# A transformer block on eight cores: one input transfer in two pieces, one norm pass in two pieces, and one projection placed ahead of the last pair of matmul groups

## The chip, the cores and the metric

The kernel runs on one Trainium2 chip, on all 8 cores. Each core runs the same program on its own sequence (the batch has 8), and the cores don't talk to one another. The metric is the device time of the slowest core, in microseconds (us); the time quoted for a kernel is the median of several executions. Each core has TensorE (PE, matmuls), VectorE (DVE), ScalarE (ACT, activation functions, which have to load a table when the kind of function changes), GpSimd (POOL) and SyncE (SP, used here for transfers). Each engine works through its own list in order; semaphores tie the lists together.

## The reference, cut to what matters

```python
h = rmsnorm(x, norm1_w)                      # x: 2048 tokens x 1024
proj = h @ w_in
q, k, v, conv_in, gate_logits = split(proj)  # q, k, v: 3 groups x 8 heads x 64
q = partial_rope(rmsnorm(q, q_norm_w), cos, sin)
k = partial_rope(rmsnorm(k, k_norm_w), cos, sin)
for g, (window, dilation) in enumerate(((128, 1), (512, 4), (2048, 16))):
    o_g, lse_g = dilated_window_attention(q[g], k[g], v[g], dilation, ...)
attn = softmax-over-groups(lse) weighted sum of o_g
y_a = attn @ w_o_attn
a, b = split(conv_in)
u = a * sigmoid(b)
y_b = silu(layernorm(depthwise_conv(u))) @ w_pw_conv
x = x + (g_a * y_a + g_b * y_b) @ w_out      # g_a, g_b: sigmoid gates of h
h2 = rmsnorm(x, norm2_w)
x = x + (silu(gt) * up) @ w_ffn_out          # gt, up: split(h2 @ w_ffn_in)
```

## The kernel before, in words

The program of a core has these stages, one after the other on TensorE: the first norm together with the conv input projection; the attention over 50 entries; the gates and the depthwise convolution; the merge and the output projection; the feed-forward part. The change lies in the first stage and in the step from it to the attention.

**First stage.** The 2048 tokens stand in four blocks b of 512, and x is held with channels in partitions, so that a block is a tile of 128 partitions x 8 chunks x 512 tokens (2 MB, float32). For each block:

- SyncE (`sync`) brings x's block from HBM. Block 0 comes in two transfers of 1 MB (semaphores `x0a` and `x0`), block 1 in one of 2 MB (`x1`), started once the first conv weights `uw0` are in, block 2 and 3 in one each behind it (`x2`, which waits for `uw2`, and `x3`). GpSimd's queue brings the weights `w_u` in four transfers (`uw0` to `uw3`) at the same time, then the mask constants and the weights of q, k and v of attention group 0 (`w_a`, three transfers), which wait for `x2`.
- ScalarE squares the block in four passes of two chunks each (`squares(b)`), TensorE adds the squares over the partitions with eight matmuls against ones (`n1_sums(b)`, two per pass), and ScalarE makes the reciprocal root of the sum with a Ln and an Exp (`root(b)`).
- VectorE multiplies the eight chunks by norm weight and root (`norm1(b)`, eight passes, L846), which gives `hT`, the operand of every later projection. Each pass adds one to the semaphore `n1_h`.
- TensorE then does four pairs of matmul groups, one pair per cc: eight matmuls for a and eight for b of `conv_in`, into two of six PSUM banks in rotation. The pair's number is u = 4b + cc. In the pair of cc = 0 the matmuls of a and b alternate, and each step kc waits for its chunk of `hT` (L301, L302); in the others b goes first and then a (L302, L305). Pair u waits until VectorE has done the product of pair u - 3, whose banks it takes. ScalarE makes the sigmoid of b (L642), VectorE the product a * sigmoid(b) (L867).

The lists are written by hand. On TensorE `n1_sums(b + 1)` stands ahead of pair cc = 2 of block 0 and ahead of pair cc = 1 of blocks 1 and 2 (`SS_AT = (2, 1, 1)`). On ScalarE `squares` and `root` of the next block stand right behind the sigmoid of pair 0 for block 1, and of pairs 3 and 7 for blocks 2 and 3. On VectorE all eight passes of `norm1(b + 1)` stand behind the product of the pair cc = `SS_AT[b]` - 1: behind products 1, 4 and 8. Behind product 12 stands `tables()`, which builds the rotary tables.

**The step to the attention.** The attention goes over 50 entries n (a group and a tile of 128 tokens). For each, TensorE projects q, k and v of the tile, 8 matmuls of 512 columns each (`project`, L314; entry 0's q is two tiles of 64 rows, 16 matmuls, L316), into banks 0, 1 and 2. q's way is: square on ScalarE (L734), sum per head on VectorE (`head_sums`, L914), Ln and Exp on ScalarE (`rms`, L652 and L654), scale on VectorE (`scaled`, L921, which frees the bank), rotary on GpSimd (`rope`, L1150 to L1153), transposition on TensorE (L433), and copy to `qT` on VectorE (L934). k goes the same way, v is copied by ScalarE. Scores, exponential, mask and the weighing of v of an entry come two turns of the loop later. The loop on TensorE starts at n = -1 with q of entry 0; turn 0 has k of entry 0, q of entry 1 and the transposition of q of entry 0; turn 1 has k of entry 1, v of entry 0, q of entry 2. From turn 2 on scores and weighing fill in as well. Ahead of its first rotary GpSimd fills three value tiles with ones (`v_one`, L1140), once all 16 products are done.

Of the kernel before, what the change touches and what calls it, by code (L numbers as in the profile page):

```python
# [8 lines left out]
ALU = mybir.AluOpType  # L9
AF = mybir.ActivationFunctionType  # L10
AX = mybir.AxisListType
# [64 lines left out]
def build_program():  # L76
# [158 lines left out]
    def sync(e):  # L235
# [5 lines left out]
        e.dma_start(out=xr[1], in_=x_d[1]).then_inc(sem("x1"), 16)  # L241
# [32 lines left out]
    def tensor(e):  # L274
# [9 lines left out]


        e.wait_ge(sem("ones"), 1)
        n1_sums(0)
        for b in range(NT):
            for cc in range(4):
                u = 4 * b + cc  # L290
                if b < 3 and cc == SS_AT[b]:
                    n1_sums(b + 1)
                if b == 0:
                    e.wait_ge(sem("uw%d" % cc), 16)
# [13 lines left out]

        def project(bank, w, keys, n):
            parts = tiles_of(n, keys)  # L310
            for kc in range(8):
                for r0, rows, toks in parts:
                    if rows == 128:
                        mm = e.matmul(psb[bank], lhsT=hT[:, kc, toks], rhs=w[:, kc, :], start=(kc == 0), stop=(kc == 7))  # L314
                    else:
                        mm = e.matmul(psb[bank][r0:r0 + 64, :], lhsT=hT[:, kc, toks], rhs=w[:, kc, :], start=(kc == 0),  # L316
                                      stop=(kc == 7), tile_position=(0, r0))
            return mm
# [55 lines left out]
        for n in range(-1, NE + 2):  # L374
# [227 lines left out]
    def scalar(e):  # L602
        def squares(b):
            for j in range(4):
                if j == 0:
                    e.wait_ge(sem("x0a" if b == 0 else "x%d" % b), 16)
                if b == 0 and j == 2:
                    e.wait_ge(sem("x0"), 16)
                if b >= 1:
                    e.wait_ge(sem("n1_mm"), 4 * (b - 1) + j + 1)  # L610
                e.activation(out=sqx[:, 2 * j:2 * j + 2, :], in_=xr[b % 3][:, 2 * j:2 * j + 2, :], func=AF.Square).then_inc(sem("n1_sq"), 1)

        def root(b):
# [7 lines left out]
            e.activation(out=rs1[b % 2], in_=rs1[b % 2], func=AF.Exp, scale=-0.5).then_inc(sem("n1_rstd"), 1)  # L621

# [10 lines left out]
        for b in range(NT):  # L633
# [3 lines left out]
            for cc in range(4):  # L637
# [56 lines left out]
        for n in range(-1, NE + 2):  # L694
# [33 lines left out]
            if 0 <= n + 1 < NE:  # L728
                e.wait_ge(sem("q_mm"), n + 2)
                if n + 1 >= 1:  # L730
                    e.wait_ge(sem("red_q"), n + 1)
                if n + 1 == 0:
                    e.wait_ge(sem("n1_h"), 32)
                e.activation(out=sq_q, in_=psb[0], func=AF.Square).then_inc(sem("sq_q"), 1)  # L734
# [69 lines left out]
    def vector(e):  # L804
# [35 lines left out]
        def norm1(b):  # L840
            e.wait_ge(sem("n1_rstd"), b + 1)
            e.wait_ge(sem("x%d" % b), 16)
            if b == 0:
                e.wait_ge(sem("x0a"), 16)
            for c in range(8):
# [16 lines left out]
        norm1(0)  # L862
        for b in range(NT):
            for cc in range(4):
# [6 lines left out]
                if b < 3 and cc == SS_AT[b] - 1:  # L871
                    norm1(b + 1)
# [37 lines left out]
        def head_sums(i, sq, ss, sqsem, lnsem, rdsem):  # L910
            e.wait_ge(sem(sqsem), i + 1)
            if i >= 2:
                e.wait_ge(sem(lnsem), i - 1)
            e.tensor_reduce(out=ss[i % 2], in_=sq.rearrange("p (h c) -> p h c", h=8), axis=AX.X, op=ALU.add).then_inc(sem(rdsem), 1)  # L914

# [8 lines left out]
        for n in range(0, NE + 3):  # L924
# [15 lines left out]
            if 0 <= n < NE:  # L940
# [470 lines left out]
```

## Time and profile before

| what | value |
|---|---|
| median of 3 runs | 1178.94 us (1178.9 to 1179.22) |
| profiled execution, its own time | 1178.55 us |
| its span, slowest core (0) | 1177.0 us |
| spans of the 8 cores | 1172.7 to 1177.0 us |
| TensorE busy | 1117.8 us, 95% of the span |
| VectorE, ScalarE, GpSimd busy | 54%, 36%, 32% |

The profile is taken on one execution. Its times are counted from the span's start of a core. "Idle before" an instruction, with what released it, shows which engine waited for which. The busy end of a matmul is modelled and lies some 0.17 us behind the moment at which the next could start; where it matters the text counts from start to start. TensorE's granted clock stands at one of two levels, 1.2 or 2.4 GHz: a matmul of 512 columns starts 0.43 us after the last at the lower and 0.216 us after it at the upper one.

### The profile page before, as it was taken

Reading aid. Unit: us, or ns where it says so; the run is one execution under the profiler, and the core shown is the slowest. Engines: PE = TensorE matmul, PEld = TensorE weight load, DVE = VectorE, ACT = ScalarE, POOL = GpSimd, SP = SyncE. Lnnn points to the kernel's source line nnn. Section 1 sums busy time; section 2 is a strip of 40 time slices with the busy share of each in tenths; the row PEclk is TensorE's granted clock in tenths of the full one; section 3 lists DMA queues with packets and bytes.
Section 4 is the critical chain, followed back from the end, with each engine's and each line's share of the span. In section 5 each row is a group of like instructions: output and inputs, shape, how many; then the busy total and the mean of one; then the engine's idle time right before and its main releaser. Section 6 shows DMA issues by size and latency. Waiting matters only on the chain.

```text
span 1177.0 us, 19687 instructions; the slowest of 8 cores (1172.7 to 1177.0 us)
## 1 busy us (share of the span) xinstructions
PE 1117.8 (95%) x6219; PEld 552.8 (47%) x6336; DVE 635.1 (54%) x870; ACT 429.2 (36%) x742; POOL 374.8 (32%) x515
## 2 busy tenths in 40 slices
PE   4898999899989998988999999999999999999998
PEld 1343555555556664543444444444444444444443
DVE  5454777788888997479245775121332122332134
ACT  3634666566656886455412223111001111001100
POOL 1004766666664887341045544000000000000000
PEclk9999999999999999998999999999999999999999
DMA  8933140600020003213762237833101233000025
GB/s 196 235 57 50 18 80 2 108 2 2 2 46 2 2 2 51 35 19 55 122 127 72 72 100 124 134 65 54 28 1 27 54 62 56 1 1 1 1 90 197
DMA packets 39540, 69.17 MB, mean 59 GB/s; under 512 B 19984, under 2 KB 20624, under 8 KB 37136
## 3 DMA queue, kind: packets, MB, share of 16 engines
q0 software_dynamic: 11808, 38.34, 19.3%
q1 hardware_dynamic: 27632, 29.56, 9.0%
q8 instruction: 55, 0.90, 0.3%
q14 instruction: 45, 0.37, 0.1%
HBM read 93.64 MB, written 8.39 MB: 87 GB/s over the span
## 4 chain that ended last, share of the span: by engine, by line
PE 89%; DMA 2%; issue 2%; ACT 2%; DVE 2%; POOL 2%; ACTq 0%; SPq 0%; DVEq 0%; POOLq 0%
PE ps_all L314 20%; PE ps_all L580 13%; PE ps_all L596 13%; PE ps_all L575 13%; PE ps_all L370 9%; PE ps_all L548 4%; PE ps_all L358 3%; PE ps_all L515 2%; PE ps_all L521 2%; DMA arena<-xb 2%; PE ps_all L333 1%; PE ps_all L302 1%; PE ps_all L316 1%; PE ps_all L433 1%; DVE arena L846 1%
## 5 line engine op out<-in xcount | busy, mean ns | idle before, releaser
L314 PE MATMUL ps_all<-arena 128*128 128x512 bf16 x1063 | 255.2, 383 | 5.8 <-DVE arena L921 2.6
L1083 DVE TENSOR_TENSOR arena<-ps_all,arena 128x512 bf16<-128x512 f32 x88 | 60.8, 691 | 235.4 <-PE ps_all L580 235.4
L801 ACT ACTIVATE arena<-ps_all 128x512 f32<-128x512 f32 x88 | 52.5, 597 | 356.6 <-PE ps_all L575 356.5
L314 PEld LDWEIGHTS ps_all<-arena 128*128 128x128 bf16 x1112 | 123.7, 120 | 101.0 <-issue 15.5
L580 PE MATMUL ps_all<-arena 128*128 128x512 bf16 x690 | 165.1, 379 | 0.7
L575 PE MATMUL ps_all<-arena 128*128 128x512 bf16 x690 | 164.8, 379 | 0.9 <-issue 0.2
L596 PE MATMUL ps_all<-arena 128*128 128x512 bf16 x690 | 151.7, 379 | 0.7
L370 PE MATMUL ps_all<-arena 128*128 128x512 bf16 x471 | 108.0, 389 | 7.3 <-ACT arena L757 6.6
L1105 DVE TENSOR_TENSOR arena<-ps_all,arena 128x512 f32<-128x512 f32 x96 | 66.4, 692 | 85.7 <-PE ps_all L596 85.7
L575 PEld LDWEIGHTS ps_all<-arena 128*128 128x128 bf16 x704 | 68.9, 98 | 83.4 <-issue 0.9
L596 PEld LDWEIGHTS ps_all<-arena 128*128 128x128 bf16 x704 | 68.9, 98 | 83.1
L580 PEld LDWEIGHTS ps_all<-arena 128*128 128x128 bf16 x704 | 68.9, 98 | 83.0
L1260 POOL DMA_DIRECT2D arena<-w_fi x22 | 11.9, 543 | 254.8 <-PE ps_all L580 254.2
L1150 POOL TENSOR_TENSOR arena<-arena 128x128 f32<-128x128 bf16 x98 | 55.3, 564 | 98.6 <-DVE arena L921 95.7
L370 PEld LDWEIGHTS ps_all<-arena 128*128 128x128 bf16 x480 | 47.8, 100 | 66.6 <-issue 13.2
L921 DVE TENSOR_TENSOR arena<-ps_all,arena 128x512 bf16<-128x512 f32 x98 | 67.6, 690 | 19.6 <-ACT arena L654 19.6
L914 DVE TENSOR_REDUCE arena<-arena 128x8 f32<-128x512 bf16 x98 | 66.7, 680 | 14.6 <-ACT arena L704 13.3
L664 ACT ACTIVATE arena<-ps_all 128x1024 bf16<-128x1024 f32 x64 | 65.3, 1021 | 9.3 <-PE ps_all L333 8.0
L1114 POOL TENSOR_TENSOR arena<-arena,cm_sb 128x1024 bf16<-128x1024 bf16 x32 | 68.0, 2126 | 0.0
L757 ACT ACTIVATE arena<-ps_all,vecs_sb 128x512 bf16<-128x512 f32 x64 | 43.2, 687 | 58.1 <-PE ps_all L370 51.3
L548 PE MATMUL ps_all<-arena 128*128 128x512 bf16 x250 | 56.2, 379 | 2.9 <-DVE arena L1058 1.9
L652 ACT ACTIVATE arena<-arena,cf_sb 128x8 f32<-128x8 f32 x98 | 29.5, 301 | 68.7 <-DVE arena L914 64.9
(144 smaller groups left out, 1393.5 us busy)
## 6 DMA issues: line engine op xcount, KB each, us to landing
arena<-w_fi POOLq DMA_DIRECT2D x22, 512.0 KB, 6.3
arena<-w_a POOLq DMA_DIRECT2D x9, 1024.0 KB, 11.0
arena<-xb SPq DMA_DIRECT2D x32, 256.0 KB, 2.9
outT<-arena SPq DMA_DIRECT2D x32, 256.0 KB, 2.3
arena<-xb SPq DMA_DIRECT2D x3, 2048.0 KB, 12.5
arena<-w_fo POOLq DMA_DIRECT2D x22, 256.0 KB, 7.8
arena<-arena SPq DMA_DIRECT2D x128, 32.0 KB
arena<-w_g POOLq DMA_DIRECT2D x15, 256.0 KB, 3.7
```

The costliest lines, as they stand in the source:

```text
L314: mm = e.matmul(psb[bank], lhsT=hT[:, kc, toks], rhs=w[:, kc, :], start=(kc == 0), stop=(kc == 7))
L370: mm = e.matmul(psb[GBANK[k]], lhsT=gw_of[i][:, kc, :], rhs=hT[:, kc, tok(tb)], start=(kc == 0), stop=(kc == 7))
L548: mm = e.matmul(psb[4 + u % 2], lhsT=wo[:, c, kc, :], rhs=z[tb % 2][:, kc, :], start=(kc == 0), stop=(kc == 7))
L575: mm = e.matmul(psb[2 * (nf % 2)], lhsT=fiw[f % 6][:, 0, kc, :], rhs=h2[tb][:, kc, :], start=(kc == 0), stop=(kc == 7))
L580: mm = e.matmul(psb[2 * (nf % 2) + 1], lhsT=fiw[f % 6][:, 1, kc, :], rhs=h2[tb][:, kc, :], start=(kc == 0), stop=(kc == 7))
L596: mm = e.matmul(psb[4 + nd % 4], lhsT=fo[:, c * 128:(c + 1) * 128], rhs=aT[tb][:, fi, :], start=(fi == 0), stop=(fi == len(grp) - 1))
L664: e.activation(out=pv[:, :, :, 0:nq], in_=st[:, :, :, 0:nq], func=AF.Exp, scale=0.125).then_inc(sem("at_exp"), 1)
L914: e.tensor_reduce(out=ss[i % 2], in_=sq.rearrange("p (h c) -> p h c", h=8), axis=AX.X, op=ALU.add).then_inc(sem(rdsem), 1)
L921: e.tensor_tensor(out=out[i % 2].rearrange("p (h c) -> p h c", h=8), in0=psb[bank].rearrange("p (h c) -> p h c", h=8), in1=rb, op=ALU.mult ...
L1083: e.tensor_tensor(out=aT[tb][:, fi, :], in0=psb[2 * (nf % 2) + 1], in1=sgf[nf % 2], op=ALU.mult).then_inc(sem("ffn_a"), 1)
L1105: e.tensor_tensor(out=x1[tb][:, c, :], in0=psb[4 + nd % 4], in1=x1[tb][:, c, :], op=ALU.add).then_inc(sem("ffn_acc"), 1)
L1114: return e.tensor_tensor(out=pv, in0=pv, in1=mb, op=ALU.mult)
```

## The change

Three things are changed.

1. Block 1 of x comes in two transfers of 1 MB, with the semaphores `x1a` and `x1`, as block 0 does. ScalarE's first two square passes of block 1 wait for `x1a` only, the third for `x1`.
2. VectorE's eight norm passes of blocks 1, 2 and 3 are cut into two halves of four. The first half stands where all eight stood; the second stands behind the next product.
3. q of entry 0 is projected on TensorE ahead of pair 15, the last one; its square on ScalarE stands behind the sigmoid of pair 14, and its head sums on VectorE behind the product of pair 14. The loop now starts at n = 0, and v of entry 0 is projected in turn 0, behind k of entry 0, no longer in turn 1 behind k of entry 1.

```diff
@@ sync @@
-        e.dma_start(out=xr[1], in_=x_d[1]).then_inc(sem("x1"), 16)
+        e.dma_start(out=xr[1][:, 0:4, :], in_=x_d[1][:, 0:4, :]).then_inc(sem("x1a"), 16)
+        e.dma_start(out=xr[1][:, 4:8, :], in_=x_d[1][:, 4:8, :]).then_inc(sem("x1"), 16)
@@ tensor @@
+                if u == 15:
+                    e.wait_ge(sem("wq0"), 16)
+                    e.wait_ge(sem("n1_ln"), 4)
+                    e.wait_ge(sem("n1_h"), 32)
+                    project(0, wb[QW[0]], False, 0).then_inc(sem("q_mm"), 1)
...
-        for n in range(-1, NE + 2):
+        for n in range(0, NE + 2):
...
-            if 0 <= n - 1 < NE and HASK[n - 1]:
+            if n == 0:
+                e.wait_ge(sem("wv0"), 16)
+                e.wait_ge(sem("cv_u"), 16)
+                project(2, wb[VW[0]], True, 0).then_inc(sem("v_mm"), 1)
+            if 1 <= n - 1 < NE and HASK[n - 1]:
@@ scalar @@
-                    e.wait_ge(sem("x0a" if b == 0 else "x%d" % b), 16)
-                if b == 0 and j == 2:
-                    e.wait_ge(sem("x0"), 16)
+                    e.wait_ge(sem(("x0a", "x1a", "x2", "x3")[b]), 16)
+                if b < 2 and j == 2:
+                    e.wait_ge(sem(("x0", "x1")[b]), 16)
...
+                if u == 14:
+                    q_square(0)
@@ vector @@
-                    norm1(b + 1)
+                    norm1(b + 1, 0, 4)
+                if b < 3 and cc == SS_AT[b]:
+                    norm1(b + 1, 4, 8)
+                if u == 14:
+                    head_sums(0, sq_q, ss_q, "sq_q", "ln_q", "red_q")
```

What that makes of VectorE's list in the first stage, before: L846 (128x512) is a norm pass, L867 the product of a pair.

```order
L846 SCALAR_TENSOR_TENSOR arena<-arena,vecs_sb 128x512 x8
L867 TENSOR_TENSOR arena<-ps_all,arena 128x16x32 x2
L846 SCALAR_TENSOR_TENSOR arena<-arena,vecs_sb 128x512 x8
L867 TENSOR_TENSOR arena<-ps_all,arena 128x16x32 x3
L846 SCALAR_TENSOR_TENSOR arena<-arena,vecs_sb 128x512 x8
L867 TENSOR_TENSOR arena<-ps_all,arena 128x16x32 x4
L846 SCALAR_TENSOR_TENSOR arena<-arena,vecs_sb 128x512 x8
```

The same place of VectorE's list in the changed kernel, where L863 is the norm pass and L890 the product.

```order
L863 SCALAR_TENSOR_TENSOR arena<-arena,vecs_sb 128x512 x8
L890 TENSOR_TENSOR arena<-ps_all,arena 128x16x32 x2
L863 SCALAR_TENSOR_TENSOR arena<-arena,vecs_sb 128x512 x4
L890 TENSOR_TENSOR arena<-ps_all,arena 128x16x32
L863 SCALAR_TENSOR_TENSOR arena<-arena,vecs_sb 128x512 x4
L890 TENSOR_TENSOR arena<-ps_all,arena 128x16x32 x2
L863 SCALAR_TENSOR_TENSOR arena<-arena,vecs_sb 128x512 x4
L890 TENSOR_TENSOR arena<-ps_all,arena 128x16x32
L863 SCALAR_TENSOR_TENSOR arena<-arena,vecs_sb 128x512 x4
L890 TENSOR_TENSOR arena<-ps_all,arena 128x16x32 x3
L863 SCALAR_TENSOR_TENSOR arena<-arena,vecs_sb 128x512 x4
L890 TENSOR_TENSOR arena<-ps_all,arena 128x16x32
```

Products 2, 5 and 9 now stand between the halves of blocks 1, 2 and 3.

TensorE's list at the step to the attention, before, from pair 14 on (L302 and L305 are the pairs, L316 is q of entry 0, L314 every other projection, L433 and L442 the transpositions of q and k):

```order
L302 MATMUL ps_all<-arena 128x512 x8
L305 MATMUL ps_all<-arena 128x512 x8
L302 MATMUL ps_all<-arena 128x512 x8
L305 MATMUL ps_all<-arena 128x512 x8
L316 MATMUL ps_all<-arena 64x512 x16
L314 MATMUL ps_all<-arena 128x512 x16
L433 MATMUL ps_all<-cm_sb,arena 128x128 x4
L314 MATMUL ps_all<-arena 128x512 x24
L433 MATMUL ps_all<-cm_sb,arena 128x128 x4
L442 MATMUL ps_all<-cm_sb,arena 128x128 x4
```

The same in the changed kernel (L320 and L323 are the pairs, L293 q of entry 0, L291 the other projections, L445 and L454 the transpositions):

```order
L320 MATMUL ps_all<-arena 128x512 x8
L323 MATMUL ps_all<-arena 128x512 x8
L293 MATMUL ps_all<-arena 64x512 x16
L320 MATMUL ps_all<-arena 128x512 x8
L323 MATMUL ps_all<-arena 128x512 x8
L291 MATMUL ps_all<-arena 128x512 x24
L445 MATMUL ps_all<-cm_sb,arena 128x128 x4
L291 MATMUL ps_all<-arena 128x512 x16
L445 MATMUL ps_all<-cm_sb,arena 128x128 x4
L454 MATMUL ps_all<-cm_sb,arena 128x128 x4
```

q of entry 0 stands ahead of pair 15. Ahead of the first transposition stand three projections (k0, v0, q1) where two stood (k0, q1), and behind it two (k1, q2) where three stood (k1, v0, q2).

## Rows read from the trace of the kernel before

**Rows 1.** Page, part 4: chain that ended last, share of the span by engine
```profile
PE 89%; DMA 2%; issue 2%; ACT 2%; DVE 2%; POOL 2%; ACTq 0%; SPq 0%; DVEq 0%; POOLq 0%
```

**Rows 2.** Timeline, core 0: start us, duration us, engine, line, count [idle before <-releaser]
```profile
9.39 2.00 ACT L611 ACTIVATE arena<-arena 128x1024 bf16<-128x1024 f32 x2 [6.51 <-DMA arena<-xb]
12.69 2.00 ACT L611 ACTIVATE arena<-arena 128x1024 bf16<-128x1024 f32 x2 [1.30 <-DMA arena<-xb]
...
18.11 0.33 SPq L241 DMA_DIRECT2D arena<-xb  x1
...
30.72 3.90 ACT L611 ACTIVATE arena<-arena 128x1024 bf16<-128x1024 f32 x4 [4.53 <-DMA arena<-xb]
31.68 0.33 SPq L243 DMA_DIRECT2D arena<-xb  x1
...
43.13 0.53 POOL L1130 DMA_DIRECT2D cm_sb<-cmats  x1 [21.05 <-DMA arena<-xb]
```

**Rows 3.** Windows: us, busy (count) PE PEld DVE ACT POOL, clock, DMA share, GB/s
```profile
18.57:31.92 13.35, 9.10 (x33) 3.47 (x34) 5.18 (x8) 4.83 (x7) 1.05 (x2) 1.00 1.01 237
```

**Rows 4.** Page, part 6: transfers, count, KB each, us from issue to landing
```profile
vecs_sb<-vecs SPq DMA_DIRECT2D x1, 137.0 KB, 2.3
```

**Rows 5.** Timeline, core 0: blocks 1 and 2 of the first stage
```profile
31.92 0.59 PE L281 MATMUL ps_all<-arena,ones_sb 128*128 128x512 bf16 x2 [4.25 <-ACT arena L611]
...
47.13 1.89 PE L281 MATMUL ps_all<-arena,ones_sb 128*128 128x512 bf16 x7
...
43.68 3.88 ACT L611 ACTIVATE arena<-arena 128x1024 bf16<-128x1024 f32 x4
...
41.17 5.38 DVE L846 SCALAR_TENSOR_TENSOR arena<-arena,vecs_sb 128x512 bf16<-128x512 f32 x8
46.47 1.28 DVE L867 TENSOR_TENSOR arena<-ps_all,arena 128x512 bf16<-128x512 f32 x2
```

**Rows 6.** Timeline, core 0, TensorE and VectorE: first pairs of blocks 2 and 3
```profile
59.77 1.28 DVE L867 TENSOR_TENSOR arena<-ps_all,arena 128x512 bf16<-128x512 f32 x2
...
60.71 0.38 PE L301 MATMUL ps_all<-arena 128*128 128x512 bf16 x1 [1.34 <-DVE arena L867]
...
77.75 0.38 PE L301 MATMUL ps_all<-arena 128*128 128x512 bf16 x1 [1.34 <-DVE arena L867]
```

**Rows 7.** Timeline, core 0, all engines: the step to the attention
```profile
91.65 1.92 PE L316 MATMUL ps_all<-arena 128*64 128x512 bf16 x16
92.58 0.69 DVE L867 TENSOR_TENSOR arena<-ps_all,arena 128x512 bf16<-128x512 f32 x1 [2.76 <-ACT arena L642]
93.39 2.73 POOL L1140 MEMSET arena<- 128x1024 bf16 x3 [48.14 <-DVE arena L867]
...
93.73 0.60 ACT L734 ACTIVATE arena<-ps_all 128x512 bf16<-128x512 f32 x1 [1.25 <-PE ps_all L316]
...
94.43 0.69 DVE L914 TENSOR_REDUCE arena<-arena 128x8 f32<-128x512 bf16 x1 [1.16 <-ACT arena L734]
95.19 1.28 ACT L652 ACT_TABLE_LOAD   x1 [0.87 <-DVE arena L914]
96.49 0.30 ACT L652 ACTIVATE arena<-arena,cf_sb 128x8 f32<-128x8 f32 x1
...
97.19 0.69 DVE L921 TENSOR_TENSOR arena<-ps_all,arena 128x512 bf16<-128x512 f32 x1 [2.08 <-ACT arena L654]
...
98.03 3.45 PE L314 MATMUL ps_all<-arena 128*128 128x512 bf16 x8 [2.62 <-DVE arena L921]
...
98.98 0.45 POOL L1153 TENSOR_TENSOR arena<-arena 128x128 bf16<-128x128 f32 x1
...
101.31 0.39 PE L433 MATMUL ps_all<-cm_sb,arena 128*128 128x128 bf16 x4
...
101.54 5.34 PE L314 MATMUL ps_all<-arena 128*128 128x512 bf16 x24
...
101.95 0.48 DVE L934 TENSOR_SCALAR arena<-ps_all,vecs_sb 128x512 bf16<-128x512 bf16 x1 [1.99 <-PE ps_all L433]
```

More of the change, by code:

```diff
@@ L283, in n1_sums, with project @@
                     mm.then_inc(sem("n1_mm"), 1)
+        def project(bank, w, keys, n):
+            parts = tiles_of(n, keys)
+            for kc in range(8):
+                for r0, rows, toks in parts:
+                    if rows == 128:
+                        mm = e.matmul(psb[bank], lhsT=hT[:, kc, toks], rhs=w[:, kc, :], start=(kc == 0), stop=(kc == 7))
+                    else:
+                        mm = e.matmul(psb[bank][r0:r0 + 64, :], lhsT=hT[:, kc, toks], rhs=w[:, kc, :], start=(kc == 0),
+                                      stop=(kc == 7), tile_position=(0, r0))
+            return mm
         e.wait_ge(sem("ones"), 1)
@@ L306, in tensor @@
                 mm.then_inc(sem("cv_ab"), 1)
[L309 to L318, printed above, removed]
         def scores(m, half):
@@ L621, in root, with q_square @@
             e.activation(out=rs1[b % 2], in_=rs1[b % 2], func=AF.Exp, scale=-0.5).then_inc(sem("n1_rstd"), 1)
+        def q_square(n):
+            e.wait_ge(sem("q_mm"), n + 1)
+            if n >= 1:
+                e.wait_ge(sem("red_q"), n)
+            if n == 0:
+                e.wait_ge(sem("n1_h"), 32)
+            e.activation(out=sq_q, in_=psb[0], func=AF.Square).then_inc(sem("sq_q"), 1)
         e.wait_ge(sem("cf"), 1)
@@ L692, in inverse_exp @@
             e.activation(out=rd, in_=rd, func=AF.Exp, scale=-1.0).then_inc(sem("fin_rd"), 1)
-        for n in range(-1, NE + 2):
+        for n in range(0, NE + 2):
             m = n - 2
@@ L728, in scalar @@
             if 0 <= n + 1 < NE:
[L729 to L734, printed above, removed]
+                q_square(n + 1)
             if 0 <= n - 4 < NE and ENT[n - 4][0] == 2:
@@ L838, in vector, with norm1 @@
         e.tensor_tensor(out=vecs[:, V_WQK:V_WQK + 1], in0=vecs[:, V_WQK:V_WQK + 1], in1=vecs[:, V_WQK + 1:V_WQK + 2], op=ALU.mult).then_inc(sem("wqk"), 1)
-        def norm1(b):
+        def norm1(b, c0, c1):
             e.wait_ge(sem("n1_rstd"), b + 1)
             e.wait_ge(sem("x%d" % b), 16)
-            if b == 0:
-                e.wait_ge(sem("x0a"), 16)
-            for c in range(8):
+            if b < 2:
+                e.wait_ge(sem(("x0a", "x1a")[b]), 16)
+            for c in range(c0, c1):
                 e.scalar_tensor_tensor(out=hT[:, c, tok(b)], in0=xr[b % 3][:, c, :], scalar=vecs[:, V_N1W + c:V_N1W + c + 1],
@@ L860, in tables, with head_sums @@
                 e.tensor_tensor(out=tab[:, e0:e0 + n, 24:32], in0=sinv, in1=w1, op=ALU.mult).then_inc(sem("tab"), 1)
-        norm1(0)
+        def head_sums(i, sq, ss, sqsem, lnsem, rdsem):
+            e.wait_ge(sem(sqsem), i + 1)
+            if i >= 2:
+                e.wait_ge(sem(lnsem), i - 1)
+            e.tensor_reduce(out=ss[i % 2], in_=sq.rearrange("p (h c) -> p h c", h=8), axis=AX.X, op=ALU.add).then_inc(sem(rdsem), 1)
+        norm1(0, 0, 8)
         for b in range(NT):
@@ L908, in add_up @@
                                 in1=dst.rearrange("p (a h) t -> p a h t", h=2), op=ALU.add).then_inc(sem(name), 1)
[L910 to L914, printed above, removed]
         def scaled(i, bank, rs, out, rsem, tsem, scsem):
@@ L939, in vector @@
                 e.tensor_copy(out=kT[i % 2], in_=tbank[:, 512:1024].rearrange("p (a t) -> p a t", a=4)).then_inc(sem("ev_k"), 1)
-            if 0 <= n < NE:
+            if 1 <= n < NE:
                 head_sums(n, sq_q, ss_q, "sq_q", "ln_q", "red_q")
```

## The prediction

> **What bounds the kernel now.** I read the chain that ended last first: 89% of it is TensorE [rows 1], so only what takes a wait away from TensorE, or adds one, moves the end. Then I read TensorE's timeline in the first 110 us, for each "idle before" and its releaser. There the change has four places. TensorE waits 4.25 us for the squares of block 1, and those wait for x's transfer [rows 2, 5]. It waits 1.34 us for a product at the first pair of block 2, and again at that of block 3 [rows 6]. And it waits 2.62 us for the scaled q of entry 0, after which it comes back at the lower clock [rows 7]. From the attention's second turn on the work is the same in both kernels, and every later transfer is started by progress, not at a fixed time; so what TensorE has gained there it should keep.
>
> **x's block 1 in two halves.** In one piece it is issued at 18.11 and in at 30.7; ScalarE, free 4.53 us earlier, starts its four passes only then, 3.90 us in all [rows 2]. Block 0 shows how halves behave: the second is in 3.3 us behind the first (9.39 and 12.69) [rows 2]. The 16 DMA engines are busy all through this stretch (share 1.01) [rows 3], so the bytes set the landing, and half of them should be in by some 25 to 27 us. For the change it is enough that the first half comes before 28.7, since two passes then lie ahead of the second half. What is left behind the last landing is two passes of 0.97 us: 1.95 us come off the way to the sum, the root and the norm. The extra issue (0.33 us on SyncE's queue [rows 2]) has only x's later blocks behind it, the next of which waits for weights until 31.68 anyway [rows 2], so I cost it at nothing.
>
> Of the landing of the second half the trace shows no price. Lower bound 0, since the bandwidth is full. Upper bound 2.3 us, which a small transfer takes from issue to landing [rows 4], should the second half pay its start again behind the first. I take 0, since both halves of block 0 were in 12.69 us after the start of the span, with two small transfers ahead of them, where one piece of block 1 took 12.6 from its issue [rows 2].
>
> The Trainium skill, "DMA: Bandwidth & Descriptors", section "Anatomy of one DMA", gives a fixed cost of about 2.0 us for each transfer; paid in a row it would make this part 1.2 - 2.0 = -0.8 us and the time 1174.9. That speaks against the split; the 12.69 us for two halves above don't show it, since they are no longer than one piece took.
>
> **What of the 1.95 us reaches TensorE.** The norm of block 1 ran from 41.17 to 46.5 and the first pair of block 1 followed it chunk by chunk [rows 5]. Now the first half starts at 39.2, but product 2 (0.64 us, half of 1.28 [rows 5]) stands between the halves, so the last chunk comes 1.95 - 0.64 = 1.3 us earlier, at 45.2. What product 2 waits for, the sigmoid of pair 2, is there by 39.4, since pair 2 begins at 33.7 and takes 4.8 us, six of its matmuls at the lower clock; the product's turn is at 41.9. TensorE then needs the sums of block 2. Their squares began at 43.68 behind the sigmoid of pair 3, and x's block 2 came in at 43.13 [rows 2, 5]; so they can begin 0.55 us earlier at most, end at 47.0, and the last pair of sums ends at 47.65. Before it ended at 47.13 + 8 x 0.216 = 48.85 [rows 5]. Gain: **1.2 us**, with 1.3 as the upper end and, with the second half 2.3 us late, -1.1 as the lower.
>
> That TensorE begins two squares' sums early, near 28 to 29, and then idles 2.7 us, leaves the clock as it was: after a pause of 2.62 us it was at the lower level [rows 7]. It costs nothing either way, since the norm chain and block 2's squares end last.
>
> **The norm in two halves, blocks 2 and 3.** The first pair of block 2 needs product 5, which stood behind all eight passes: 5.38 us as in block 1 [rows 5]; the product starts at 59.77 and TensorE at 60.71 [rows 6]. Three pairs from 48.85 on take 48 x 0.216 = 10.4 us, so TensorE could have begun at 59.2: 1.5 us lost (1.34 in the row, the rest is the modelled end of a matmul). With product 5 behind four passes it is done 2.7 us earlier, and 2.7 is more than 1.5. The fifth chunk, now behind the product, is due 4 x 0.43 = 1.7 us after the pair begins, at 59.7, and is there at 57.2 in the shifted timeline; so the wait doesn't come back as a wait for a chunk. The same holds for block 3, with product 9. ScalarE's squares of block 3 come no later in relation to TensorE than its pair lasts; I count 0.1 us lost there. Gain: 2 x 1.5 - 0.1 = **2.9 us**. Bounds 2.5 and 3.0, since all durations are in the rows. Together with the first part 4.1 us at pair 12. `tables()` and products 13 to 15 fit as before, as they had room: product 15 follows its pair by 0.93 us (92.58 against 91.65) [rows 7].
>
> **q of entry 0 ahead of pair 15.** Call T the end of pair 15. Before, T = 91.65; then came q0 (1.85 us), k0 (1.73), the idle 2.62 with its 0.2 us of modelled tail, and q1 with 8 matmuls in 3.45 us in place of 1.73 [rows 7]. So 2.8 + 1.7 = 4.5 us lay over bare matmul time. In the changed kernel q0 is done before pair 15, and its square and sums are done within it (0.70 + 0.76 us from start to start [rows 7], against the pair's 3.45). What is left behind T:
> - ScalarE: sigmoid of pair 15 until T + 0.75, then the table load 1.28, then Ln at T + 2.05; VectorE scales 0.70 later, and TensorE sees it another 0.84 later (96.49, 97.19, 98.03 [rows 7]): T + 3.6.
> - TensorE: k0 until T + 1.73; v0 needs product 15, which starts at T + 0.93 and frees TensorE 0.94 later (59.77 to 60.71 [rows 6]): T + 1.87 to 3.6; then q1 without a pause, at the upper clock, to T + 5.3. Lost: 0.15.
> - A new wait: the transposition of q0 needs GpSimd's rotary, which can't begin before the three fills are done. They start 0.81 behind product 15 and take 2.73 [rows 7]: T + 4.5. The rotary takes 1.4 (98.03 to 99.43) [rows 7], so the transposition starts at T + 6.1. Lost: 0.8. Queued behind it are k1 and q2, and VectorE's copy and head sums of q1.
> - A second new wait: v0 no longer stands between k1 and q2. VectorE copies q0 0.64 us behind the transposition's start (101.31, 101.95 [rows 7]), sums q1 0.4 later, and from there 0.76 + 0.70 + 0.84 to TensorE: T + 6.1 + 3.35 = T + 9.5. k1 ends at T + 8.0. Lost: 1.5.
>
> New losses 0.15 + 0.8 + 1.5 = 2.5 against 4.5 before: gain **2.0 us**. From k2 on the order is as before. Bounds: 0.3 if the clock falls in one of the new pauses (8 matmuls at 0.43 for 0.216 is 1.7 us [rows 7]); 2.8 if the fills' wait is hidden.
>
> **Sum.** 1.2 + 2.9 + 2.0 = 6.1, less 0.1 for rounding at the joints: 6.0 us. On the profiled execution, 1178.55 - 6.0 = 1172.55 (the span of core 0 from 1177.0 to 1171.0). Its own time is 0.4 us under the median of 1178.94, so the median should come to **1172.9 us**. The slowest core sets it, core 0 now; which core is last may change, by some tenths of a us.
>
> **The rivals.**
> - A: the clock falls in the step to the attention. For it: after the 2.62 us pause it was down, and now three pauses stand within 8 us. Against: after pauses of 1.34 us TensorE kept 0.216 per matmul [rows 6], and the largest new one is 1.5. Time: gain 4.1 + 0.3, so 1174.5. Chance 0.12.
> - B: the second half of x lands late, by up to 2.3 us, and block 1 gives from 0 to -1.1. For it: one transfer more in a full stretch. Against: block 0's halves. Time: 1174.1 to 1175.2. Chance 0.12.
> - C: the gain doesn't reach the end, since the attention's steady turns take it back, for instance when weighing waits for GpSimd's mask. For it: only that waits on the mask exist. Against: TensorE is 89% of the chain, and each turn is started by what TensorE did two turns before. Time: 1177 to 1179. Chance 0.05.
> - D, slower: the second half of block 1's norm now stands behind product 2, thus behind pair 2, thus behind the weights `uw2`, which share the DMA engines with x's halves. Before, the norm didn't depend on pair 2. Place: VectorE at 42 us; there are 2.5 us of slack, so it decides when `uw2` lands later than some 36 us (31.68 before, when the next transfer is issued that waits for it [rows 2]). Each us beyond costs TensorE one us; to come out slower by over 0.2% it has to eat the 6.0 us of gain and 2.4 more, with `uw2` at 44.6. Time: 1181.3 and more. Nothing in the rows points to it but the full DMA. Chance 0.03.
>
> **How the numbers follow.** The forecast (1172.9, plus or minus 1) has 0.68. The range, 1171.4 to 1175.2, holds it with A and B and leaves out C, D and tails on both sides. A change of 0.2%, 2.4 us, is about what a measurement of this kernel can tell. Forecast, A and B are all faster by more than that: 0.92. C within it: 0.05. D slower: 0.03.
>
> **What would show it.** In the changed profile: two squares of block 1 near 26 us and two near 30.7; the first matmul of block 2 without an idle of 1.34 before it, near 58.1, and that of block 3 near 73.7; k0, v0 and q1 in one run at the upper clock; idle of some 0.8 us ahead of the first transposition, released by GpSimd, and some 1.4 us ahead of q2, released by VectorE. The prediction is wrong if x's second half comes after 31.2, if the clock is at its lower level after pair 15, or if the time from k2 to the end is longer than before.

## The result, and the profile after

The changed kernel takes 1176.89 us (median of 22 executions), where the kernel before took 1179.62 us beside it on the same chip. The ratio is 0.9977, with a 95% interval of 0.9969 to 0.9985: 2.7 us faster, where 6.0 were forecast. The time lies 1.7 us above the upper end of the range. In some executions the cores of one die show a lower clock and take longer; they are in the medians here and below but not in the ratios, so the ratios are the numbers to compare.

Timeline of the changed kernel, core 0 (columns as in [rows 2]): x's block 1, its squares, sums and norm.

```profile
17.98 0.33 SPq L241 DMA_DIRECT2D arena<-xb  x1
18.35 0.43 SPq L242 DMA_DIRECT2D arena<-xb  x1
...
26.54 2.00 ACT L623 ACTIVATE arena<-arena 128x1024 bf16<-128x1024 f32 x2 [0.37 <-DMA arena<-xb]
...
33.06 2.00 ACT L623 ACTIVATE arena<-arena 128x1024 bf16<-128x1024 f32 x2 [4.51 <-DMA arena<-xb]
...
34.26 1.96 PE L282 MATMUL ps_all<-arena,ones_sb 128*128 128x512 bf16 x4 [4.98 <-ACT arena L623]
...
41.62 2.73 DVE L863 SCALAR_TENSOR_TENSOR arena<-arena,vecs_sb 128x512 bf16<-128x512 f32 x4
...
44.27 0.68 DVE L890 TENSOR_TENSOR arena<-ps_all,arena 128x512 bf16<-128x512 f32 x1
44.87 2.73 DVE L863 SCALAR_TENSOR_TENSOR arena<-arena,vecs_sb 128x512 bf16<-128x512 f32 x4
```

The first half is there by 26.5, but the second only at 33.06, 2.3 us behind the one piece of before [rows 2]. Two square passes less lie behind it, and that only makes up for it: the norm starts at 41.62, where it was 41.17 [rows 5].

The same view, TensorE and GpSimd: the first matmuls of blocks 2 and 3, and the step to the attention.

```profile
60.57 0.38 PE L319 MATMUL ps_all<-arena 128*128 128x512 bf16 x1
...
76.19 0.38 PE L319 MATMUL ps_all<-arena 128*128 128x512 bf16 x1
...
91.96 5.65 PE L291 MATMUL ps_all<-arena 128*128 128x512 bf16 x24
...
93.79 2.73 POOL L1161 MEMSET arena<- 128x1024 bf16 x3 [49.44 <-DVE arena L890]
...
98.04 0.38 PE L445 MATMUL ps_all<-cm_sb,arena 128*128 128x128 bf16 x4 [0.42 <-POOL arena L1174]
...
101.38 1.89 PE L291 MATMUL ps_all<-arena 128*128 128x512 bf16 x8 [1.17 <-DVE arena L942]
```

Neither block begins with an idle any more, where both had 1.34 us [rows 6], and they are 15.62 us apart in place of 17.04. k, v and q of the step run as one row of 24 matmuls at the upper clock, where 2.62 us of idle and 8 matmuls at the lower one stood [rows 7]. The two new waits are there, 0.42 and 1.17 us.

One core alone is to be read with care. This table has starts on TensorE in us, each the mean of the 8 cores of a profiled execution.

| kernel | block 1 | block 2 | block 3 | first transposition | k of entry 2 |
|---|---|---|---|---|---|
| before | 42.4 | 60.1 | 77.1 | 100.2 | 106.4 |
| changed | 43.2 | 59.3 | 74.9 | 96.8 | 102.3 |

At k of entry 2 the changed kernel is 4.1 us ahead, and at the end 2.7. So there are two things to explain. Block 1 begins 0.9 us later, where the prediction had it some 2 us earlier (39.2 for its norm in place of 41.17), and more than 1 us goes lost behind the changed stretch. Of the 0.9 us some 0.7 are TensorE's clock: from the end of block 1's squares to its first pair it stood at the lower level for 3.4 us in the mean of the cores, before for 1.9. By block 2 nothing is left of this: its first pair starts 25.2 us after the squares of block 1 are done, in the changed kernel as in the one with x in one piece (after_x1_whole, below).

The chain of the profiled execution (page, part 4) is that of core 6, the slowest; behind it the row of core 6's timeline that made it so.

```profile
PE 84%; DVE 5%; DMA 3%; SPq 3%; issue 3%; ACT 1%; POOL 1%; DVEq 0%; ACTq 0%; POOLq 0%
```

```profile
598.78 1.86 PE L533 MATMUL ps_all<-arena 128*128 128x512 bf16 x4 [4.43 <-DMA arena<-arena]
```

Core 6 waited 4.43 us at the merge for the last of the 128 transfers that SyncE issues one by one. Its clock was then at the lower level for 6.8 us, which no other core had there. From the merge to the end it took 584.7 us, the other seven 577.5 to 577.9, so the share of 84%, against 89% [rows 1], says little about the change.

### The profile page after: what moved, and what is told of

It reads as the page before. It is cut to its first block, busy times and chain, and to the rows that moved or that the text cites. A ratio compares the mean times of both kernels' runs of the same rounds, so it can differ in the third digit from the quotient of the medians.

```text
span 1178.0 us, 19700 instructions; the slowest of 8 cores (1169.2 to 1178.0 us)
## 1 busy us (share of the span) xinstructions
PE 1119.2 (95%) x6219; PEld 551.9 (47%) x6336; DVE 635.2 (54%) x870; ACT 428.8 (36%) x742; POOL 376.3 (32%) x515
## 4 chain that ended last, share of the span: by engine, by line
PE 84%; DVE 5%; DMA 3%; SPq 3%; issue 3%; ACT 1%; POOL 1%; DVEq 0%; ACTq 0%; POOLq 0%
PE ps_all L291 19%; PE ps_all L592 13%; PE ps_all L608 13%; PE ps_all L587 13%; PE ps_all L560 4%; PE ps_all L377 3%; PE ps_all L365 3%; SPq L260 3%; PE ps_all L533 3%; PE ps_all L527 2%; DMA arena<-xb 2%; PE ps_all L320 2%; PE ps_all L340 1%; PE ps_all L323 1%; PE ps_all L293 1%
## 5 line engine op out<-in xcount | busy, mean ns | idle before, releaser
L291 PE MATMUL ps_all<-arena 128*128 128x512 bf16 x1064 | 254.2, 381 | 4.2 <-DVE arena L942 1.2
L818 ACT ACTIVATE arena<-ps_all 128x512 f32<-128x512 f32 x88 | 52.5, 597 | 356.6 <-PE ps_all L587 356.5
L291 PEld LDWEIGHTS ps_all<-arena 128*128 128x128 bf16 x1112 | 123.2, 120 | 99.0 <-issue 12.9
```

## The experiments

18 kernels ran, one of them the changed kernel again. "Stage A" is the time on TensorE from k of entry 2 to the depthwise convolution, nearly all of the attention. It is read on cores whose granted clock never fell in it; a fall, 3.4 us long, adds some 1.6 us. The code of this stage is the same in all rows, but for the fills noted below.

| kernel | median us | ratio to before, 95% | block 2 | k of entry 2 | stage A |
|---|---|---|---|---|---|
| before | 1178.99 to 1179.67 | | 60.1 | 106.4 | 376.6 |
| changed | 1176.89 | 0.9977 [0.9969, 0.9985] | 59.3 | 102.3 | 377.2-377.4 |
| after_again | 1176.63 | 0.9981 [0.9971, 0.999] | 59.0 | 102.1 | 377.1-377.9 |
| x_halves_only | 1181.17 | 1.0018 [1.0009, 1.0027] | 60.5 | 106.1 | 377.9-378.2 |
| norm_halves_only | 1175.17 | 0.9968 [0.9958, 0.9979] | 59.4 | 104.1 | 376.1-376.2 |
| q_move_only | 1177.06 | 0.9982 [0.9972, 0.9991] | 60.0 | 104.3 | 376.6-376.7 |
| after_x1_whole | 1174.52 | 0.9965 [0.9952, 0.9977] | 59.3 | 102.4 | 376.2-376.3 |
| x1_by_partitions | 1179.03 | 0.9998 [0.9987, 1.0008] | 62.3 | 105.3 | 376.9-377.6 |
| x1_whole_norm1_whole | 1174.78 | 0.9963 [0.995, 0.9976] | 58.3 | 101.3 | 377.4-377.7 |
| x1_whole_early_fill | 1175.8 | 0.9975 [0.9964, 0.9986] | 59.7 | 102.2 | 378.5-378.9 |
| halves_early_fill | 1175.74 | 0.9969 [0.9959, 0.9979] | 59.4 | 101.8 | 378.1 |
| x1_whole_second_wait | 1174.07 | 0.9961 [0.9949, 0.9974] | 59.5 | 102.5 | 376.2 |
| x1_whole_x3_halves | 1174.52 | 0.9965 [0.9952, 0.9977] | 59.2 | 102.2 | 375.9-376.2 |
| after_x3_halves | 1176.69 | 0.9982 [0.9973, 0.9991] | 59.1 | 102.1 | 377.4-377.8 |
| x1_halves_both_awaited | 1177.88 | 0.9991 [0.9981, 1.0] | 60.9 | 103.9 | 377.1 |
| halves_no_spare_wait | 1175.63 | 0.996 [0.9946, 0.9975] | 58.6 | 101.6 | 375.9-376.2 |
| x1_whole_spare_wait | 1175.41 | 0.9969 [0.9956, 0.9982] | 59.0 | 102.0 | 377.1-377.8 |

### The three parts, one at a time

x_halves_only is the kernel before with part 1 of the change alone, norm_halves_only with part 2, q_move_only with part 3. after_x1_whole is the changed kernel without part 1.

> The kernel before with part 1 of the change alone (x's block 1 in two transfers). Theory L (the second half lands some 2 us later than one piece did, and eats the two squares that are done early): the first pair of block 1 starts as before within 0.5 us (mean of the cores 42.4), the second squares begin near 32.1 instead of 30.1 in the mean, time within 0.5 us of before. Rival P (the prediction's): second half in at 30.1, block 1 starts 1.3 to 1.9 us earlier, time 1.2 us or more under before.

> The kernel before with part 2 alone (norm passes of blocks 1 to 3 in halves). From block 2's first pair to block 3's 15.6 us instead of 17.04 in both theories. Theory L with its second term (product 2 stands between the halves of block 1's norm and costs TensorE 0.6 us there): first pair of block 3 2.2 to 2.5 us earlier than before. Rival: product 2 costs nothing, 2.9 us earlier. Time 2.2 us (or 2.9) under before.

> The kernel before with part 3 alone (q of entry 0 ahead of pair 15, v of entry 0 in turn 0). Both theories: from the first pair of block 3 to k of entry 2 27.4 us instead of 29.4, time 2.0 us under before. Rival R (the attention takes it back): 27.4 in the stage, yet time within 0.5 us of before.

> The changed kernel with part 1 undone (x's block 1 in one transfer again). Theory L: as fast as the changed kernel within 0.6 us, since what the early squares gave the later landing took; one piece lands near 30.1 in the mean of the cores, some 2 us before the second half of the changed kernel. Rival P: 1.2 to 1.9 us slower than the changed kernel. Against before: 2.5 to 4.3 us faster by L.

Alone, parts 2 and 3 give 3.8 and 2.1 us by their ratios; together (after_x1_whole) they give 4.1 and not 5.9. At k of entry 2 they add up (2.3 and 2.1 us earlier alone, 4.0 together), so the 3.8 of part 2, where 2.2 or 2.9 were expected, is more than its stages explain: 2.3 us up to there and 0.5 in stage A. Its interval goes from 2.5 to 5.0. Part 1 costs 2.1 us by itself and, by the two ratios, 1.4 us on top of the others, though the two intervals overlap. Yet k of entry 2 starts no later with part 1 (102.3 against 102.4, 106.1 against 106.4). So what part 1 gains is lost at once in block 1, and what it costs comes later; neither theory had that, as both put x_halves_only at 0.5 us over before at most. The next two groups take these apart.

### Block 1: the landing

x1_whole_alone and x1_halves_alone let GpSimd issue the weights `uw2` and `uw3` only when block 1 of x is in. x1_quarters takes four transfers. x1_by_partitions cuts by partitions.

```diff
-        e.dma_start(out=xr[1][:, 0:4, :], in_=x_d[1][:, 0:4, :]).then_inc(sem("x1a"), 16)
-        e.dma_start(out=xr[1][:, 4:8, :], in_=x_d[1][:, 4:8, :]).then_inc(sem("x1"), 16)
+        e.dma_start(out=xr[1][0:64], in_=x_d[1][0:64]).then_inc(sem("x1a"), 16)
+        e.dma_start(out=xr[1][64:128], in_=x_d[1][64:128]).then_inc(sem("x1"), 16)
```

> The changed kernel, but x's block 1 comes in two transfers of 64 partitions each (rows of 16 KB as in one piece, where the changed kernel has 128 partitions with rows of 8 KB), and all squares of block 1 wait for both. It tells apart why the second half lands late. Theory S (row size: on a DMA engine that is shared with the weights' queue, x gets less of it with 8 KB rows): the last landing is back at 30.1 in the mean and 31 to 32.4 on the late cores, time 1 to 2 us under the changed kernel. Rival F (each transfer pays a fixed part in a row): last landing 32 in the mean, as with the 8 KB halves, and the time 1.5 to 2 us over the changed kernel, as no squares are early.

> The kernel before, but the third and fourth conv weights (uw2, uw3) are issued only when x's block 1 is in, so that little else is on the DMA engines while it comes. Only its landing counts here (the weights come late, so the whole is slower). Both theories: block 1 in one piece lands by 26 to 28 us instead of 30.1 in the mean of the cores.

> The same with x's block 1 in two transfers. Theory F (a second transfer pays a fixed part behind the first, whatever else runs): the second half lands 2 us or more behind the one piece of the run before. Theory S2 (the second transfer loses its place to the weights' queue, which it has to share with in the changed kernel): with that queue empty the second half lands within 0.5 us of the one piece.

> The kernel with x's block 1 in halves and nothing else changed, now in four transfers of 512 KB, each square waiting for its own. Theory F (a fixed part for each further transfer, 2 us): the last quarter lands 6 us behind the one piece, near 36 in the mean of the cores. Theory S2 (the later pieces compete with the weights, total bytes the same): the last one lands where the second half does, 32 to 33.

In the trace, GpSimd's issue of `w_u` marks the landing when x is alone. Timeline of x1_whole_alone, core 0:

```profile
16.09 0.33 SPq L241 DMA_DIRECT2D arena<-xb  x1
...
26.95 1.06 POOL L1127 DMA_DIRECT2D arena<-w_u  x2 [15.17 <-DMA arena<-xb]
```

And of x1_halves_alone, core 0:

```profile
18.41 0.33 SPq L241 DMA_DIRECT2D arena<-xb  x1
...
28.88 1.05 POOL L1129 DMA_DIRECT2D arena<-w_u  x2 [16.59 <-DMA arena<-xb]
```

Alone, 2 MB take 10.9 us in one piece and 10.5 in two (11.1 and 10.7 in the mean of the cores, one execution each). With the weights' queue running, the mean of the cores from the first issue until the squares of the last piece begin is 13.4 us for one piece, 15.3 for halves, 16.7 for halves by partitions and 18.6 for quarters. So a further transfer has no price of its own here; it has one of 1.7 to 1.9 us a cut only while another queue is at work. The expectations had the condition right in S2, but not its size for quarters: their last piece came at 35.3 us, where S2 had 32 to 33 and F 36. Longer rows don't help: the cut by partitions landed at 33.3, behind what both of its theories allowed (30.1 and 32). Who wins what x loses is only in part shown: `uw2` took 13.4 us beside one piece, 13.3 beside the halves of the changed kernel and 12.3 beside quarters.

The Trainium skill, "DMA: Bandwidth & Descriptors", section "Anatomy of one DMA", gives a fixed 2.0 us for each transfer issued from GpSimd; x's come from SyncE. The 1.7 to 1.9 us in competition come near it in size, but the 10.5 us of two halves alone show that it isn't paid in a row by each. Its section "Queues, rings and completion order" says that each DMA engine takes turns between the queues that have work for it; the trace agrees in so far as the split costs x time only beside the other queue.

What the two early passes are worth is told by x1_halves_both_awaited, the changed kernel with one line changed:

```diff
-                if b < 2 and j == 2:
+                if (b, j) in ((0, 2), (1, 0)):
                     e.wait_ge(sem(("x0", "x1")[b]), 16)
```

> The changed kernel, but ScalarE's first square pass of block 1 waits for both pieces. It shows what the two early passes give back: 1.95 us of squares, so k of entry 2 at 104.1 to 104.3 where the changed kernel has 102.1 to 102.3, and 1178.3 to 1178.8 at the end if TensorE keeps that. If only 1 us of it arrives (product 2 now covers the rest): 1177.6. If the tail is not fed by the start at all: 1176.7.

Here k of entry 2 starts at 103.9, against 102.1 and 102.3 in the two profiled executions of the changed kernel: the early passes are worth 1.6 to 1.8 us, and the forecast had 1.95 for them. Counted from the last landing of block 1 in each execution (31.85, 32.15 and 31.96 in the mean of the cores), it is 1.9 to 2.0. What they give is taken back by a landing 1.9 us later.

x1_whole_norm1_whole leaves block 1's norm in one piece, and x1_whole_early_fill lets GpSimd fill its value tiles early besides. halves_early_fill is the latter with all norms in halves.

```diff
-                    norm1(b + 1, 0, 4)
-                if b < 3 and cc == SS_AT[b]:
+                    norm1(b + 1, 0, 8 if b == 0 else 4)
+                if 0 < b < 3 and cc == SS_AT[b]:
@@ gpsimd, early fill only @@
-        e.wait_ge(sem("cv_u"), 16)
```

> x's block 1 in one transfer, norm passes of block 1 in one run, those of blocks 2 and 3 in halves, q moved. If product 2 between the halves of block 1's norm costs TensorE 0.6 us, this is 0.6 us under the kernel with the norm in halves everywhere: first pair of block 2 near 58.6 instead of 59.3 in the mean of the cores, time 4.7 to 5.0 us under before. Rival: the halves cost nothing there, same time as that kernel (4.1 us under before).

> The kernel of the run before, and GpSimd's three fills of the value tiles start when the sums of block 3 are done, no longer behind product 15. If the fills hold the first rotary, the idle of 0.42 us ahead of the first transposition goes, and k of entry 2 starts 0.4 to 0.8 us earlier; time 5.1 to 5.8 us under before. Rival: q2's own chain (copy, sums, root, scale) sets it, and nothing changes.

> x's block 1 in one transfer, norm passes of all three blocks in halves, q moved, and GpSimd's fills early. The last run with early fills ended 1.1 us later in the mean of its cores than its twin without, although it gained 0.57 us from block 3 to entry 2. If early fills do good, this kernel is 0.5 us under its twin without them (4.7 us under before in the mean of the cores); if they harm by a way of their own, it is 1 us over it (3.2 us under before).

Without product 2 between the halves block 2 starts 1.0 us earlier than in after_x1_whole, of which 0.6 are left once the landing of each is taken off. The early fills take the wait of 0.42 us ahead of the first transposition away. Yet none of the three ends clearly earlier than after_x1_whole (ratios 0.9963, 0.9975 and 0.9969 against 0.9965), where 0.5 to 1.7 us less had been forecast; only the third's rival, 1 us over, came close. Stage A is 1.2 us longer in the first and 1.9 to 2.6 in the two with early fills.

### Stage A: a wait that nobody needs

Stage A has a length of its own in each kernel, the same within some tenths on all its cores whose clock did not fall, whenever they enter it. Five more kernels look for what sets it. x1_whole_second_wait is after_x1_whole with a spare wait on ScalarE. x1_whole_x3_halves and after_x3_halves bring block 3 of x in two transfers.

> The changed kernel with x's block 1 in one transfer (as in x1_whole kernel of the first series, 4.1 us under before), but ScalarE's third square pass of block 1 keeps a wait of its own, on the same semaphore, already full. ScalarE's list is that of the changed kernel, SyncE's has one transfer less. If the 1.5 to 2 us by which the changed kernel ends later than the one with x in one piece come from the transfer (its landing, or what it does to later transfers), this ends like that one: 1174.5 to 1175.0. If they come from the other instructions on ScalarE: 1176.5.

> The changed kernel with block 1 of x in one piece and block 3 in two, both pieces awaited ahead of its first squares; there is slack there, since ScalarE does the squares behind the sigmoid of pair 7, some 15 us after the transfer is issued. The number of transfers is that of the changed kernel, the landing of block 1 that of before. Theory of the landing alone: 1174.5 to 1175.0, k of entry 2 starts at 102.4 in the mean of the cores. Rival, one transfer more anywhere shifts what comes later in the program (in the traces the part after k of entry 2 is 1.3 to 2.1 us longer with halves than without): k of entry 2 as before at 102.4, but 1176.3 to 1176.8 at the end.

> The changed kernel with block 3 of x in two pieces as well, both awaited. Theory of the landing alone: as the changed kernel, 1176.6 to 1176.9. Rival of the count of transfers: if each adds, 1178.3; if it is the parity of something, 1174.8.

Neither a wait on ScalarE nor a further transfer makes the stage longer, and a second one on top of the first doesn't either. What is left is VectorE's list: part 1 also makes the norm passes of block 1 wait for `x1a`, beside the root and `x1`, ahead of each half. The diff ahead of the prediction leaves this line out, and so does its list of the three parts. The root comes behind squares of both halves, so it waits for nothing. One kernel takes it from the changed kernel:

```diff
@@ vector, norm1; halves_no_spare_wait against the changed kernel @@
-            if b < 2:
-                e.wait_ge(sem(("x0a", "x1a")[b]), 16)
+            if b == 0:
+                e.wait_ge(sem("x0a"), 16)
@@ vector, norm1; x1_whole_spare_wait against after_x1_whole @@
-            if b == 0:
+            if b < 2:
                 e.wait_ge(sem("x0a"), 16)
```

> The changed kernel without one superfluous wait: VectorE's norm passes of block 1 no longer wait for x's first half by themselves (the root they also wait for comes behind both halves). Nothing moves in time before the attention. In the stage from k of entry 2 to the depthwise convolution every kernel so far has a time of its own on the cores whose clock never fell there: 376.1 to 376.3 us with x in one piece and VectorE's wait absent, 377.1 to 377.8 us in the five kernels with x in pieces, which all have this wait. Theory of VectorE's instruction list: 376.2 in that stage and 1175.0 to 1175.5 at the end. Rival, the halves themselves do it: 377.4 and 1176.7.

> The changed kernel with x's block 1 in one piece, plus a superfluous wait on VectorE at the norm passes of block 1, for a semaphore that has been full since block 0. Theory of VectorE's instruction list: 377.4 us from k of entry 2 to the depthwise convolution on cores whose clock doesn't fell there, and 1175.7 to 1176.2 at the end, against 376.2 and 1174.1 to 1174.8 without the wait. Rival, the halves themselves: 376.2 and 1174.5.

Both go as the theory of VectorE's list says. In these two pairs stage A is 376 us without the wait and 377 to 378 with it, whether x comes in halves or not. At the end the wait costs 2.0 us in the one pair (ratios 0.996 and 0.9977) and 0.6 in the other (0.9969 and the 0.9961 to 0.9965 of its three twins, mean 0.9964). In the mean of the cores' spans over all these executions it is 2.2 and 1.3 to 1.7 us, with a standard error of some 0.3. That it is there is plain from the stage; its size at the end is known less well, and x1_whole_spare_wait's 1175.41 lies just under its expectation.

Where in the stage? Set against halves_no_spare_wait, the changed kernel's turns agree within 0.4 us up to entry 38, and the next eight take 1.0 us more. Windows of these eight, core 1 of each, first halves_no_spare_wait (columns as in [rows 3]), both at full clock:

```profile
368.03:420.56 52.53, 52.53 (x386) 35.64 (x385) 48.80 (x73) 43.89 (x89) 41.29 (x63) 1.00 0.01 2
```

Then the changed kernel:

```profile
369.70:423.27 53.57, 53.39 (x386) 35.57 (x385) 47.63 (x73) 43.90 (x89) 42.16 (x63) 1.00 0.01 2
```

The counts are the same; VectorE is busy 1.2 us less and GpSimd 0.9 more. Groups of instructions in the same stretch (line, engine, operation, tiles, shapes, count, busy us, mean ns of one, idle before), halves_no_spare_wait:

```profile
L973 DVE TENSOR_TENSOR arena<-arena,cm_sb 128x1024 bf16<-128x1024 bf16 x8 | 6.9, 858 | 0.7 <-ACT arena L693 0.5
...
L1172 POOL TENSOR_TENSOR arena<-arena 128x128 f32<-128x128 bf16 x16 | 6.9, 429 | 0.0
```

The changed kernel:

```profile
L973 DVE TENSOR_TENSOR arena<-arena,cm_sb 128x1024 bf16<-128x1024 bf16 x8 | 6.0, 747 | 0.3 <-ACT arena L693 0.2
...
L1172 POOL TENSOR_TENSOR arena<-arena 128x128 f32<-128x128 bf16 x16 | 9.3, 580 | 0.0
```

VectorE's mask product (L973) and GpSimd's rotary product (L1172) meet. One turn, timeline of halves_no_spare_wait, core 1:

```profile
405.31 0.43 POOL L1172 TENSOR_TENSOR arena<-arena 128x128 f32<-128x128 bf16 x1
405.42 0.87 DVE L973 TENSOR_TENSOR arena<-arena,cm_sb 128x1024 bf16<-128x1024 bf16 x1
```

The same turn in the changed kernel, core 1:

```profile
407.93 0.68 DVE L973 TENSOR_TENSOR arena<-arena,cm_sb 128x1024 bf16<-128x1024 bf16 x1
408.00 0.90 POOL L1172 TENSOR_TENSOR arena<-arena 128x128 f32<-128x128 bf16 x1
```

Whoever starts 0.1 us ahead keeps its own time, 0.43 or 0.68 us, and the other is stretched to 0.9. GpSimd seems the tighter of the two in these entries: when it loses, its later product L1192 comes late, and VectorE's addition of the group (L934) waits for that, 1.8 us over the eight entries against 0.3. TensorE's turns are longer by 1.0 us at the same place; its single waits there are too small for the trace to name what ended them. The Trainium skill, "SBUF — State Buffer", section "SBUF: two separate sides", says that VectorE and GpSimd share a pair of ports by an exclusive lock, which a VectorE instruction with two inputs in SBUF (the mask product is one) and a GpSimd instruction that reads SBUF contend for, and that the one that starts first holds it for the whole instruction. The two turns above agree in who is delayed; the delayed one ends 0.55 and 0.29 us behind the other, a little less than its own time of 0.68 and 0.43.

The same reading holds in the profiled executions of all 17 kernels of the table, on each core whose clock did not fall in the stage. It compares the mean time of the second rotary product (L1172 here) with what the eight turns of entries 39 to 46 take:

| kernels | second rotary product, us | eight turns, us |
|---|---|---|
| before, norm_halves_only, q_move_only, after_x1_whole, x1_whole_second_wait, x1_whole_x3_halves, halves_no_spare_wait | 0.43 | 52.5 to 52.6 |
| x1_whole_norm1_whole | 0.46 | 52.7 to 52.8 |
| the six with the spare wait and halves, and x1_whole_spare_wait | 0.52 to 0.62 | 53.1 to 53.6 |
| x1_whole_early_fill, halves_early_fill | 0.61 to 0.63 | 53.7 to 53.9 |

So the longer stage comes with the same flip in the early fills too, without the wait: the wait is one edit of several that bring it on. In x1_whole_norm1_whole most of the 1.2 us lies in other turns.

**What stays open:** why a wait that VectorE passes at 41 us shifts it by 0.1 us at 370 us. It acts by its place in VectorE's list, since the same wait on ScalarE does nothing, but no view here shows how. That the flip is what makes the turns longer is read from the traces and was not tried by itself.

## Why the prediction was wrong

- **The landing of x's second half** is the step that failed: "I take 0, since both halves of block 0 were in 12.69 us after the start of the span". It was 1.9 us in the mean of the cores, 2.3 on core 0. The row was taken for the wrong case: `uw0` was issued only at 9.92, behind the first of block 0's halves, and on core 0 the first of its packets starts at 12.5 us, as the second one lands, so the halves had the engines for themselves; block 1's halves share the DMA engines with `uw2` and `uw3`. The share of 1.01 [rows 3] said that the engines were full, and "the bytes set the landing" was read out of it; it doesn't say whose bytes. At block 2 the first part and the first norm gain together came to 0.8 us, where 2.65 were worked out: 1.9 us missed. Rival B named this mechanism and a right bound, 2.3 us, and had a chance of 0.12.
- **The two early passes**, 1.95 us: 1.6 to 1.8 measured, 1.9 to 2.0 counted from the landing. Right.
- **The early sums:** "leaves the clock as it was" did not hold (3.4 us at the lower level in place of 1.9 ahead of block 1's first pair), but "It costs nothing either way" did, by block 2.
- **The norm in halves, blocks 2 and 3:** both idles of 1.34 us are gone, and from block 2 to block 3 it is 1.4 us less, as worked out. Product 2 between the halves of block 1's norm costs 0.6 us (x1_whole_norm1_whole), as the prediction has it in its first part. Right; the 3.8 us of norm_halves_only at the end are more than this accounts for.
- **q ahead of pair 15:** 2.0 us expected, 2.1 measured for that part alone, and 2.05 from block 3 to k of entry 2 on core 0 (1.9 in the mean). The waits were foreseen at their places; the clock stayed at its upper level, so rival A didn't happen. Most of this gain is the clock's: on core 3 of before, where it did not fall at this step, the same way took 28.0 us and not 29.3 to 29.7, against 27.4 to 27.6 in the changed kernel.
- **"What TensorE has gained there it should keep"** is the second step that failed. Stage A became 0.7 us longer than before (377.3 against 376.6, read on one core of before and in agreement with three of q_move_only), and without the spare wait it would have become 0.5 shorter. Rival C had the place, the attention's steady turns, but another mechanism (weighing that waits for GpSimd's mask) and a price of 4 to 6 us, far too high. The full diff has the extra wait; the prediction does not name it and so puts it at nothing, as it waits for nothing.
- **The sum:** 6.0 - 1.9 - 0.7 = 3.4, against 2.7 measured. The other 0.7 us is not in these two stretches. A second fall of the clock at 520 to 540 us costs a core 2.4 us; in the profiled executions 4 of 8 cores of before passed without it and 1 of 8 of the changed kernel, 2 of 8 in its repetition, and 0 to 3 of 8 in the other kernels, with and without the change's parts. That looks like chance, but it was not settled.
- **Rival D** was far off: product 2 began at 44.27 right behind the first half of the norm and waited for nothing.

The forecast said what would prove it wrong, and two of its three signs happened: x's second half after 31.2 us (33.06), and a longer way from k of entry 2 to the end.

**The best version** can't be told from its neighbours: halves_no_spare_wait, after_x1_whole, x1_whole_second_wait, x1_whole_x3_halves and x1_whole_norm1_whole, all without the spare wait, stand at 0.996 to 0.9965 of before, 1.4 to 2 us under the changed kernel, with intervals that overlap. Without the wait, x in halves shows no gain over one piece.

## What to carry to other kernels

Here a transfer cut in pieces landed later as a whole while another queue was at work on the DMA engines, by 1.7 to 1.9 us a cut, so take its price from a stretch with the same competition, and cut only where the early half is worth more than that. Where VectorE and GpSimd work at once in a tight loop, look at which of the two starts first: here, where the order had flipped, eight turns took 1 us more. And compare stages on cores with the same clock history before a difference at the end is explained; a length that is the same on all of them belongs to the program.

## What the runs showed that was not expected

- A wait that was always fulfilled, on VectorE at 41 us, made the attention some 1.2 us longer, 1.0 of it in eight turns from 370 us on; an earlier fill on GpSimd did the like.
- Two transfers in a row cost nothing more than one when alone (10.7 against 11.1 us), and 1.9 us more beside another queue.
- The cores land x at different times in the same execution: block 1 of before came between 27.95 and 32.39 us, and in each pair of neighbours (0 and 1, 2 and 3, and so on) one core was 1.8 to 4.4 us behind the other.
- The clock falls for 3.4 us at fixed places of the program on some cores and not on others: 1.6 us each in the attention, 2.4 for a second one at 520 to 540 us. With that and the landing of x, the slowest of 8 cores is some 3.5 us over their mean.
